# The low part of the v columns made by GpSimd instead of VectorE, in a decoder layer with product-key experts

## What was changed

In the down phase the subtraction that makes `v_lo` is taken out of VectorE's program and put into GpSimd's, where it stands between the row fetches: for each expert tile GpSimd issues the fetches up to two short of what VectorE's schedule will consume, then subtracts, then issues the last two. The function `due` is moved up so that both engines' programs can use it. ScalarE gets one wait at the end, before it uses `v_raw` as scratch.

```diff
+        def due(m, j):
+            return in_up + (Rows.STEPS - in_up) * (GROUP * m + j + 1) // (GROUP * NGROUP - GROUP)
...
             act.wait_ge(eps_ready, 1)
+            act.wait_ge(vlo_done, ETILES)
...
                 nc.vector.tensor_tensor(a, a, g_raw[p][:, :, j], ALU.mult).then_inc(coef, 1)
                 if i is not None:
                     use(i)
-                dve.wait_ge(vhi_done, e + 1)
-                nc.vector.tensor_tensor(v_lo[:, p, j], v_raw[:, b], v_hi[:, p, j].bitcast(F32), ALU.subtract).then_inc(vlo_done, 1)
                 if i is not None:
                     use(i + 1)
...
         @block.gpsimd
         def _(pool):
-            for n in range(in_up + NBUF, Rows.STEPS):
-                rows.fetch(pool, nc, n)
+            def v_low(e):
+                b, p, j = e % 2, e // GROUP % 2, e % GROUP
+                pool.wait_ge(vhi_done, e + 1)
+                nc.gpsimd.tensor_tensor(v_lo[:, p, j], v_raw[:, b], v_hi[:, p, j].bitcast(F32), ALU.subtract).then_inc(vlo_done, 1)
+
+            for e in range(GROUP):
+                v_low(e)
+            fetched = in_up + NBUF
+            for q in range(ETILES - GROUP):
+                until = min(Rows.STEPS, NBUF + due(q // GROUP, q % GROUP))
+                while fetched < until - 2:
+                    rows.fetch(pool, nc, fetched)
+                    fetched += 1
+                v_low(q + GROUP)
+                while fetched < until:
+                    rows.fetch(pool, nc, fetched)
+                    fetched += 1
```

More of the change, by code:

```diff
@@ L840, in _ @@
             done = in_up
-            def due(m, j):
-                return in_up + (Rows.STEPS - in_up) * (GROUP * m + j + 1) // (GROUP * NGROUP - GROUP)
             for m in range(NGROUP - 1):
```

## The computation

```python
# 1024 tokens, D = 1024, 16384 experts (128 x 128), 8 heads x 16 picks each
def block(args):
    x_b, idx_b, g_b = args
    u = expert_u[idx_b]
    act = jax.nn.gelu(jnp.einsum('thkd,td->thk', u, x_b))
    vv = expert_v[idx_b]
    return jnp.einsum('thk,thkd->td', g_b * act, vv)
...
x = x + gate2 * rms_norm(y, norm_g[l, 3])
```

## Where the time went without the edit

| | |
|---|---|
| time, median of 3 (lowest to highest) | 3160.67 us (3160.18 to 3161.33) |
| the profiled execution: own time, span | 3167.87 us, 3166.1 us |
| down phase in the span | from 2196 us to the end |
| busy in it, 2400 to 3000 us (600 us): PE, DVE, ACT, POOL | 568.4, 561.6, 143.0, 349.1 us |
| granted clock of PE there | 0.97 to 0.98 |
| DMA engines there | full (share 1.02 to 1.03), 374 to 381 GB/s |
| bytes moved from 2400 to 3000 us | 226.38 MB |

### Profiler output for the unedited kernel

The page is one execution under the profiler, slowest core; times in us unless marked ns, Lnnn a source line. Parts: engine busy times, 40 slices in busy tenths (PEclk is TensorE's granted clock), DMA queues, the critical chain, the costliest instruction groups (busy, mean ns, idle before and its releaser), DMA issues. The chain is left out here.

```text
span 3166.1 us, 43207 instructions
## 1 busy us (share of the span) xinstructions
PE 2802.2 (89%) x15167; PEld 2445.5 (77%) x15167; DVE 2447.6 (77%) x4426; ACT 1264.7 (40%) x2390; POOL 1097.2 (35%) x778
## 2 busy tenths in 40 slices
PE   7999788989988998989988888886899999999998
PEld 4779455767778888889988888886777777877776
DVE  4512567459999998888888665665999999999998
ACT  4111456221221478877777783112222222222222
POOL 0000000001113343433334554553556555555552
PEclk9999678989998999999999999998999999999999
DMA  6710000323327777777777888998999999999997
GB/s 260 265 40 2 28 0 27 106 82 103 105 94 242 236 277 245 266 266 261 275 260 270 313 315 327 331 321 290 371 378 386 366 385 374 375 376 377 384 384 274
DMA packets 309138, 794.29 MB, mean 251 GB/s; under 512 B 26592, under 2 KB 125568, under 8 KB 304896
## 3 DMA queue, kind: packets, MB, share of 16 engines
q0 software_dynamic: 110592, 402.70, 35.9%
q1 hardware_dynamic: 197248, 385.62, 33.9%
q10 hardware_dynamic: 1152, 4.19, 0.3%
HBM read 694.11 MB, written 98.30 MB: 250 GB/s over the span
## 5 line engine op out<-in xcount | busy, mean ns | idle before, releaser
L92 POOL DMA_INDIRECT fetched<-u_rows,row_index x384 | 560.5, 1460 | 928.2 <-DVE row_act L110 842.8
L378 PE MATMUL ps_up<-h_hi,col_hi 128*128 128x320 f32 (+1 forms) x2288 | 571.2, 331 | 157.9 <-DVE col_lo L469 74.5
L92 POOL DMA_INDIRECT fetched<-v_cols,row_index x384 | 532.8, 1387 | 412.6 <-DVE row_sum L115 370.0
L110 DVE CUSTOM_DVE_ANT_0 fetched<-fetched,h_rows_then_gates 128x1024 f32<-128x1024 f32 x384 | 470.4, 1225 | 188.7 <-DMA fetched<-u_rows,row_index 149.9
L378 PE MATMUL ps_up<-h_hi,col_lo 128*128 128x320 f32 (+1 forms) x2288 | 557.6, 325 | 4.9 <-issue 4.9
L378 PE MATMUL ps_up<-h_lo,col_hi 128*128 128x320 f32 (+1 forms) x2288 | 558.3, 325 | 0.0
L378 PEld LDWEIGHTS ps_up<-h_hi,col_hi 128*128 128x128 f32 x2288 | 397.9, 195 | 182.7 <-issue 159.9
L115 DVE SCALAR_TENSOR_TENSOR row_sum<-fetched,row_act,row_sum 128x1024 f32<-128x1024 f32 x381 | 487.7, 1280 | 41.9 <-DMA fetched<-v_cols,row_index 39.7
L761 PE MATMUL ps_y<-v_hi,coef_hi 128*128 128x512 f32 x1280 | 406.9, 400 | 77.7 <-DVE coef_lo L836 75.0
L378 PEld LDWEIGHTS ps_up<-h_hi,col_lo 128*128 128x128 f32 x2288 | 400.5, 194 | 16.3 <-issue 5.2
L378 PEld LDWEIGHTS ps_up<-h_lo,col_hi 128*128 128x128 f32 x2288 | 401.8, 195 | 11.4
(11 more groups left out here) (236 smaller groups left out, 3699.0 us busy)
## 6 DMA issues: line engine op xcount, KB each, us to landing
stage<-cols SPq DMA_DIRECT2D x144, 512.0 KB, 6.2
stage<-v_cols SPq DMA_DIRECT2D x128, 512.0 KB, 7.8
expert_act<-stage SPq DMA_DIRECT2D x128, 320.0 KB, 6.1
expert_gate<-g_buf SPq DMA_DIRECT2D x20, 2048.0 KB, 12.0
stage<-expert_act SPq DMA_DIRECT2D x128, 320.0 KB, 6.3
g_raw<-expert_gate SPq DMA_DIRECT2D x64, 320.0 KB, 10.0
h_rows_then_gates<-expert_gate SPq DMA_DIRECT2D x64, 320.0 KB, 9.5
z_n<-w_ada SPq DMA_DIRECT2D x32, 512.0 KB, 6.6
```

The costliest lines, as they stand in the source:

```text
L92: nc.gpsimd.indirect_dma_start(self.buf[:, n % NBUF], None, rows, bass.IndirectOffsetOnAxis(ap=self.at[:, tile, k:k + 1], axis=0)).then_in ...
L110: nc.vector.tensor_tensor_reduce(out=row, in0=row, in1=self.h[:, tile], scale=1.0, scalar=0.0, op0=ALU.mult, op1=ALU.add, accum_out=pick). ...
L378: mm = pe.matmul(ps_up[:, b, half, 0:width], w[:, b, k], h[:, k, a:a + width], start=(k == 0 and i == 0), stop=(k == DC - 1 and i == 2))
```

## A guess before measuring

VectorE was taken to set the pace: 5.78 us of work plus 2.3 us of subtraction make 8.08 us a tile, 0.7 us more over 125 tiles, 88 us in all. Forecast 3248 us, range 3190 to 3320 us.

## Timing with the edit

Run time went up by 4.2%.

The changed kernel takes 3295.21 us (median; 3293.42 to 3298.18) against 3161.0 us of the kernel before: ratio 1.0424, 95% interval 1.0406 to 1.0442, or 134 us slower. The profiled execution has a span of 3296.4 us.

What follows compares the result with a forecast made beforehand.

Steps and rivals of the forecast that it cites:

- The two engines hold each other up: Down phase: GpSimd waits for VectorE operations with two SBUF inputs (fetch ends 0.82 us after), and its subtraction keeps them out.
- The term that was mis-sized: Down phase, VectorE's tile: the subtraction's whole 2.3 us on GpSimd added to 5.78 us of work, giving 8.08 us.
- the prediction's mechanism: Down phase: the subtraction on GpSimd, reading throughout, keeps VectorE's two-SBUF-input operations out, 2.3 us a tile.
- The term that was left unpriced: GpSimd's program in the down phase: the fetches also queue behind the subtraction; no time was given.
- The duration on GpSimd: The subtraction on GpSimd, with two inputs: estimated at 2.3 us, from 1.09 to 1.61 us for one input.
- The other side, near 3130 us: Down phase: the subtraction reads in VectorE's gaps without holding it up; DMA and TensorE limit the kernel; faster 13%.
- The prediction's limit of 7.15 us a tile: Down phase: if nothing else happened, DMA and TensorE would hold the expert tile near 7.15 us, 32 us off.

## Afterwards

### Why the prediction was right in direction and range, and wrong about what sets the pace

**The outcome and its main cause.** Moving the subtraction made the kernel 134 us slower (4.2%), all in the down phase. The main cause is the time that the subtraction takes in GpSimd's in-order program, which it nearly fills: 2.40 us there, against 1.22 us on VectorE, between the three row fetches of each expert tile. GpSimd's own work per tile rose from 4.4 to 7.7 us, in a tile that had 7.4 us before and has 8.3 now. Rows then come late, VectorE waits for them, and TensorE for VectorE and GpSimd. With fills of 2.60 us that read nothing in place of the subtraction, the kernel took 3254.6 us; with no engine making the low part, 3146.8 us. These 108 us come with time on GpSimd that neither reads nor delays a VectorE operation. TensorE also waited for the fills, and VectorE for TensorE (49 of 600 us), but with the subtraction in place and TensorE freed from waiting for it the kernel gained only 12 us. The second cause, some 41 us, is that the subtraction's reads hold up VectorE. Against both stands the relief of VectorE, 12 us. The runs side by side (GpSimd's work is fetches, the other operation and the gaps marked "issue", from 2400 to 3000 us, by the number of tiles in it):

| GpSimd does beside the fetches | time, us | GpSimd's work a tile, us | tile, us |
|---|---|---|---|
| nothing; VectorE subtracts (before) | 3161.0 | 4.42 | 7.41 |
| nothing; nobody subtracts | 3146.8 | 4.12 | 7.23 |
| one fill, 0.97 us | 3159.0 | 5.33 | 7.32 |
| two fills, 2.60 us | 3254.6 | 7.27 | 8.22 |
| the subtraction, result unused | 3283.2 | 7.79 | 8.22 |
| the subtraction (the change) | 3295.2 | 7.69 | 8.33 |
| the subtraction, six row buffers | 3211.2 | 7.58 | 8.11 |
| the subtraction behind all three fetches | 3501.4 | 7.50 | 10.00 |

With 5.3 us of work a tile, GpSimd's time is nearly free; with 7.3 us, about what the tile needs otherwise, it costs over 100 us. But the tile always stays longer than GpSimd's work, and the last row shows that waits can make it far longer. The 0.6 to 1.0 us by which the tile exceeds GpSimd's work in the runs of 3295.2 and 3254.6 us are, on GpSimd, waits for a row buffer to be freed (0.66 and 1.00 us a tile). So it is not GpSimd's length alone that sets the pace, but the circle of fetch, transfer and consumption through four buffers, in which GpSimd now has the largest part; how the loss divides between the length and the number of buffers is open. With six buffers the down phase of the changed kernel was 35 us shorter, and the other 46 us of that run's gain lay in the phase ahead, which uses the same buffers.

**The two engines hold each other up: right.** The prediction read this from fetches of 1.28 and 1.68 us that ended 0.82 us after VectorE's operation. In the changed kernel, VectorE's row operation with two SBUF inputs took 1.54 us on average, and 1.28 us in the run with fills that only write; the addition with one input in PSUM kept its 1.22 us even inside a subtraction. The Trainium skill, SBUF — State Buffer, section Who interferes with whom, states just this: two SBUF inputs on VectorE contend with a GpSimd instruction that reads SBUF, not with one that only writes. For the subtraction and the fills the traces agree. For the fetches, from which the prediction took its support, the same section reports otherwise: it has VectorE's `tensor_tensor` not stalling DMA started by GpSimd. Here fetches that met such an operation ended 0.82 us after it, and the measurement decides.

**The term that was mis-sized.** The prediction added the whole 2.3 us of the subtraction to VectorE's tile (5.78 + 2.3 = 8.08 us) and kept VectorE as what sets the pace. VectorE was busy 484.0 us for 72 tiles, 6.72 us a tile. The work without the subtraction was 5.78 us by the prediction's sum and 5.89 us in the run where no engine subtracts, so VectorE was held up for 0.8 to 0.9 us, and it was idle for 8.33 - 6.72 = 1.61 us. Laid over VectorE's timeline, 171 us of subtractions in the stretch fell on idle time of VectorE for 76 us and on additions from PSUM for 23 us. With six row buffers, where rows came in time, VectorE was busy 7.40 us a tile and held up for 1.5 us, and hardly idle but for TensorE: there the prediction's mechanism comes nearer to the pace. Swapping the subtraction for fills of similar length gave back 41 us (3295.2 to 3254.6 us, from two sessions; the fills were 0.2 us longer, so the reads may cost somewhat more).

**The term that was left unpriced.** "The fetches also queue behind the subtraction on GpSimd" stood in the prediction without a time. It was the larger part. The rows gave a warning: about three fetches of 1.40 us each, 4.3 us a tile, and 2.3 us on top make 6.7 us of a tile of 7.4. They did not show the rest of the 7.69 us: with no buffer to wait for, gaps between the fetches appear (0.69 us a tile, before 0.09), and the fetches grew to 1.50 us. That the forecast came within 47 us of the measured time, and 8.08 us near the measured 8.33 us, is luck in part: one term was too large and one missing. It put the change at 88 us where 134 us were measured.

**The duration on GpSimd: right.** 2.3 us were estimated from one-input operations of 1.09 and 1.61 us, with no row for the step to two inputs, and 2.40 us were measured. The Trainium skill, GPSIMD Engine Reference, section 3.1, gives 4497 ns for 2048 elements of a two-input addition; half of that is an estimate of 2.25 us, and the trace is 7% above.

**The other side, near 3130 us, was out of reach.** Even with the subtraction gone from every engine the kernel took 3146.8 us, 12 us under the kernel before, at 387 GB/s and with TensorE busy 574 of 600 us. The prediction's limit of 7.15 us a tile, 32 us off, was given without its working; the run without the subtraction had 7.23 us a tile in the stretch. Little was to be had because TensorE had been busy 568 of 600 us before, with the DMA engines full.

**That TensorE waits for the low part is a symptom.** It waited 76 of 600 us for it. With the result unused and this wait removed, TensorE waited 76 us for the coefficients instead, and the kernel took 3283.2 us, 12 us less.

### What to carry to other kernels

Before moving work to an engine that seems idle (GpSimd was busy 35% of the launch and 58% of the stretch in question), add up its in-order program for one pass of the loop, with the new operation at the speed of that engine and with the gaps that waits hide, and compare it with the loop's pace. Well below the pace the time was nearly free (7 us for 0.97 us a tile), near it it was not (108 us for 2.60). Price that sum besides the contention, and find out first what the relief itself can bring; here it was 12 us. When a wait is taken away, look at what is met next: with more row buffers VectorE no longer waited for rows, and was held up longer by the subtraction instead. In an engine that also issues transfers, the place of the new operation must not stand behind a transfer that waits, through other engines, for its result.

### What the runs showed of the hardware that was not expected

- A row fetch on GpSimd takes 0.94 us when VectorE is idle or in the addition from PSUM; otherwise it ends 0.82 us after VectorE's operation, also when that operation was itself held up by GpSimd (a fetch of 1.77 us behind a row operation of 1.90 us). In the down phase of the kernel before this held for 364 of the 369 fetches that started inside such an operation; a fetch that started within 0.1 us of the operation's start took 0.94 us. The two engines lengthen each other in turn.
- Two SBUF inputs were not needed for being held up: the multiplication that starts a row sum, with one full input, takes 0.75 us alone, and took 2.98 us where it met a subtraction (2569.49 us in the changed kernel).
- A row operation of VectorE that starts during the subtraction ends 1.09 us after it, wherever in it it started (3.3 us at the longest), where alone it takes 1.28 us. Some 0.2 us of it seem to be done by then.
- Fills on GpSimd took 0.97 us for 1024 and 1.70 us for 1900 float32 elements per partition, and cost VectorE nothing while they ran.
- TensorE's granted clock, as a mean over 600 us, fell from 0.98 to 0.92 in the changed kernel, where it waited 76 us for the low part, and was 0.99 with no engine making it. The mean matmul of the first of the three products grew from 398 to 416 ns. Since TensorE still waited at each group, the waits and not this slowdown are the likelier limit; no run separates them.
- Moving the subtraction by two fetches within GpSimd's program made the kernel another 206 us slower (3501.4 us), by a circle of waits through TensorE and VectorE.
